# The rotary key's block of a streaming encoder step, computed from the unsplit input in column groups

## The chip, the cores and the metric

One core of a Trainium2 chip runs the whole program. The metric is the device time of one execution in microseconds; where several executions are given, the median counts. The engines are PE (TensorE, matmul), DVE (VectorE), ACT (ScalarE), POOL (GpSimd) and SP (which here only issues transfers). They run side by side and wait for each other by semaphores.

## The reference, cut to what matters

One layer of an encoder for 1024 prompt frames and 8 x 16 sample frames, 1152 together, with model width 1024. Everything is fp32. The change concerns the first projection alone:

```
h = rmsnorm(x, g_mix); z = h @ w_in
cq, ckv, kpe, rq, rk, rv, rg, sq, sk, sv = split(z)      # 256, 128, 32, 7 x 256 columns
q   = rmsnorm(cq, g_q_lora) @ w_q_up
ckv = rmsnorm(ckv, g_kv_lora)
kpe = rope(kpe, pos)                                      # the rotary key, 32 columns
... three kinds of attention, output projection, memory attention, ConvFFN, final rmsnorm
```

## The kernel before

Activations lie feature-major: 128 features on the partitions, 1152 frames along the free axis, in three chunks of 384 (`NCH` = 3). `w_in` is laid out as 18 blocks of 128 columns, each 128 x 8 x 128 in `wstream`. Four fifths of the program's matmuls are products in three parts: an fp32 operand is split into a rounded part and a remainder (`act_hi`, `act_lo`; `w_hi`, `w_lo`), both fp32r, and hi x hi, hi x lo and lo x hi are summed in PSUM. A block is thus 3 chunks x 8 feature blocks x 3 = 72 matmuls with 384 columns (`input_chunk`, `split_products`).

The blocks run in the order of `IN_ORDER`: n = 0 to 17 is the place, the list's entry the block. Blocks 0 and 1 (by place) run while x comes in. Block 2 follows, then blocks 3 to 6, each followed by a pair of the memory's key and value blocks (`memory_pair`); before pair 0, `memory_sums` sums the memory's squares, and ACT takes the root. Then come block 7, the retention with blocks 8 to 10 among its small matmuls, and blocks 11 to 17. Places 10, 11, 12, 13 hold the query latent (10, 11), the key latent (12) and **the rotary key (13)**. The rotary key has 32 columns; its block of 128 is [kpe, kpe with its halves swapped, kpe, swapped], so that one multiplication by cosines and sines and one addition rotate it later. Between blocks 11 and 15 stand normalisations: PE sums squares with fp32 matmuls against `ones` or `bd` (`sums`, three chunks of 512, 512 and 128 frames in banks 6 and 7 by turns), ACT takes the roots (`roots`), DVE takes reciprocals and multiplies (`normalise_heads`, `norm_latent`). Between them, in its fixed order, DVE evacuates the blocks out of PSUM and multiplies by 1/rms (`z_evacuate`):

```
z_evacuate(12)
normalise_heads(1, sumsq1)       # reciprocal L1627, multiplications L1629 and L1634
z_evacuate(13)
norm_latent(Z_CQ, 2, Q_CQ, "g_q")  # reciprocal L1523, two multiplications L1526
z_evacuate(14)
norm_latent(Z_CKV, 1, Q_CKV, "g_kv")
```

ACT's roots for the key latent (`Q_CKV`) write into the tile that `norm_latent` of the query latent reads, so they wait for its two multiplications (`lora_normed`). The third chunk of `sums(Q_CKV)` goes to the bank of the first, so PE waits there for the first of these roots (`sum_used`).

SP loads the weights in 26 slots into two buffers (`w_raw`). POOL splits each in two passes, `w_hi` (L895) and `w_lo` (L898), or `w_mem_hi` and `w_mem_lo` for the memory's blocks; a pass waits until PE has used the slot two before of its kind (`w_used`). Slots 0 to 3 are blocks 0 to 3, slots 4 and 5 the first memory pair, 6 is block 4, 7 and 8 the second pair, and so on; block 13 is slot 21, blocks 14, 15 and 16 are slots 22, 23 and 24. The memory's split parts (`w_mem_*`) and, on their other end, `rope_cos` and `rope_sin` lie where x_in, the unsplit input, lay before; so their writers wait until x has been split and squared.

Of the kernel before, what the change touches and what calls it, by code (L numbers as in the profile page):

```python
# [198 lines left out]


# [119 lines left out]
def build(nc, io):  # L320
    ctx = ExitStack()
    with ctx:
# [51 lines left out]
        sumsq = r("sumsq", [P, T])  # L374
        assert off_a - r.at >= 0
# [214 lines left out]
        new_done, new_ready, o_heads, o_sample = sem("new_done"), sem("new_ready"), sem("o_heads"), sem("o_sample")  # L590
# [114 lines left out]
        def _(sp):  # L705
# [22 lines left out]
            sp.dma_start(bd[:], io["bd"]).then_inc(consts_in, 16)  # L728

# [8 lines left out]
            for slot in range(2, W_OUT):  # L738
                if slot == 4:
                    sp.wait_ge(x_split, KB)  # L740
                    sp.wait_ge(x_summed, KB)
                    sp.dma_start(rope_cos[:], io["rope_ret"][0]).then_inc(rope_in, 16)
                    sp.dma_start(rope_sin[:], io["rope_ret"][1]).then_inc(rope_in, 16)
                if slot == 17:

                    sp.wait_ge(w_used, MEM_SLOT[7] + 1)
                    sp.wait_ge(mem_evac, 8)
                    for dst, src in ((ret_mask[:], io["ret_mask"]), (q_decay[:], io["q_decay"]),
                                     (k_decay[:], io["k_decay"][:, :, :, 0:2]), (s0[:], io["s0"]), (own[:], io["own"])):
                        sp.dma_start(dst, src).then_inc(ret_in, 16)  # L750
                if slot == 20:
                    sp.wait_ge(ret_state, NTILE)
                    sp.dma_start(io["o_state"], state[:]).then_inc(stored_state, 16)
                    sp.wait_ge(s0_new, 8)
                    sp.dma_start(io["o_s0"], s0[:]).then_inc(stored_s0, 16)
                if slot == W_OUT - 1:
                    sp.wait_ge(sum_used, Q_HEAD + 6)
                    sp.dma_start(hide[:], io["before"][:, 1]).then_inc(hide_in, 16)
                sp.wait_ge(w_split, slot - 1)
                load_weights(slot)  # L760
# [128 lines left out]
        def _(pool):  # L889
# [18 lines left out]

            for slot in range(2, 16):
                k = slot % 2  # L910
                pool.wait_ge(w_loaded[k], 16 * (slot // 2) + 16)
                if slot in MEM_SLOT:
                    j = MEM_SLOT.index(slot)
                    if j < 2:
                        pool.wait_ge(x_split, KB)
                        pool.wait_ge(x_summed, KB)
                    else:
                        pool.wait_ge(w_used, MEM_SLOT[j - 2] + 1)
                    split_memory(k, j % 2, slot - 1)
                else:  # L920
                    pool.wait_ge(w_used, IN_SLOT[IN_SLOT.index(slot) - 2] + 1)
                    split(k, slot - 1)
            with pool.Fori(8, W_OUT // 2) as i:
# [30 lines left out]
        def _(act):  # L954
# [43 lines left out]
            last.then_inc(m_rounded, 1)  # L998
            roots(Q_MEM, D, m_rstd, MEM)
# [240 lines left out]
            act.wait_ge(new_done, 1)  # L1240
            act.activation(ckv_new[:], bank[7][:, 0:P], ACT.Copy).then_inc(new_ready, 1)
# [797 lines left out]
        def _(pe):  # L2039
# [61 lines left out]
            def memory_values():  # L2101
                pe.wait_ge(mem_evac, 8)
                pe.wait_ge(consts_in, 48)
# [71 lines left out]

            input_block(2)
            for n in range(3, 7):
                input_block(n)
# [104 lines left out]
            for p, src in enumerate((square, square1)):  # L2283
                pe.wait_ge(head_squared, p + 1)
                sums(Q_HEAD + 3 * p, bd, src)
                input_block(12 + p)
            pe.wait_ge(lora_squared, 2)
            for n, b, at, w in sum_chunks(Q_CQ):
                pe.wait_ge(sum_used, n - 1)
                pe.matmul(bank[b][:, 0:w], ones[:], square[:, at:at + w], start=True, stop=False)  # L2290
                pe.matmul(bank[b][:, 0:w], ones[:], square2[:, at:at + w], start=False, stop=True).then_inc(sum_ready, 1)
            input_block(14)
# [226 lines left out]
            pe.transpose(bank[7][:, 0:P], z[:, Z_CKV, TP:T], ident[:]).then_inc(new_done, 1)  # L2519
# [6 lines left out]
            for n in range(1, DB + 2):  # L2526
# [19 lines left out]
                if n >= 2:  # L2546
                    b = n - 2
                    pe.wait_ge(o_evac, T_MLA_S + b)
                    if b == 0:
                        pe.wait_ge(new_ready, 1)  # L2550
# [400 lines left out]
```

## Time and profile before

| | |
|---|---|
| median of 3 executions | 1714.25 us (1713.03 to 1714.32) |
| the profiled execution | 1713.44 us, of it 1711.6 from first to last instruction |
| busy: PE, DVE, ACT, POOL | 1680.4, 1078.8, 537.6, 495.7 us |
| granted TensorE clock, mean | 0.999 of full |
| DMA, mean | 70 GB/s |

A busy time is the union of an engine's instructions in the span. PE's matmuls are pipelined, so that a record (0.34 us for 384 columns) is longer than the step to the next (0.17 us). A plain fp32 matmul stands in the trace as two records. The trace names tiles of PSUM `bank` (banks 4 to 7) or `scores` (banks 0 to 3).

### The profile page before, as it was taken

How to read it: one execution, taken by the hardware profiler on the slowest of the kernel's cores; microseconds unless marked ns; L12 is line 12 of the kernel's file. 1: busy time of each engine (PE TensorE's matmuls, PEld its weight loads, DVE VectorE, ACT ScalarE, POOL GpSimd, SP SyncE). 2: the span in 40 equal slices, each digit the busy share in tenths (PEclk: the TensorE clock that was granted, in tenths of full speed). 3: DMA queues.
4: the chain of work that ended last, by engine and by line, in shares of the span. 5: the costliest groups of instructions: out<-in, count | busy, mean ns of one | idle time of the engine just before them, and what ended most of it. 6: DMA issues, size and time to landing. Idle time of an engine off the chain costs nothing.

```text
span 1711.6 us, 26475 instructions
## 1 busy us (share of the span) xinstructions
PE 1680.4 (98%) x10481; PEld 1554.5 (91%) x10481; DVE 1078.8 (63%) x1437; ACT 537.6 (31%) x956; POOL 495.7 (29%) x221
## 2 busy tenths in 40 slices
PE   9999999999999999999999999999999999999997
PEld 8998799766666799998999999999999999999997
DVE  7774456796666655437677656565655656565568
ACT  6221211586665542115332120211202021120235
POOL 2682122000000214330234343333334333333431
PEclk9999999999999999999999999999999999999999
DMA  6221111411122314316211111111111111111113
GB/s 230 80 84 65 60 32 38 136 36 63 62 99 69 112 54 148 119 38 265 89 38 42 45 37 49 37 49 37 43 43 37 49 37 49 37 43 43 38 47 111
DMA packets 35293, 119.28 MB, mean 70 GB/s; under 512 B 5008, under 2 KB 8304, under 8 KB 32912
## 3 DMA queue, kind: packets, MB, share of 16 engines
q1 hardware_dynamic: 32912, 108.76, 19.4%
q10 hardware_dynamic: 2304, 9.44, 1.6%
q8 instruction: 56, 0.92, 0.2%
q14 instruction: 21, 0.17, 0.0%
HBM read 100.73 MB, written 15.17 MB: 68 GB/s over the span
## 4 chain that ended last, share of the span: by engine, by line
PE 92%; DVE 3%; ACT 2%; issue 1%; POOL 1%; DMA 0%; SPq 0%; DVEq 0%; ACTq 0%; POOLq 0%
PE scores L2044 36%; PE bank L2044 34%; PE scores L2315 3%; PE bank L2372 3%; PE scores L2140 2%; PE bank L2396 2%; PE bank L2053 1%; PE scores L2337 1%; PE scores L2062 1%; PE bank L2426 1%; PE bank L2430 1%; PE bank L2389 1%; PE bank L2666 1%; DVE kbuf L1691 1%; ACT m_prob L1307 0%
## 5 line engine op out<-in xcount | busy, mean ns | idle before, releaser
L895 POOL TENSOR_TENSOR w_hi<-w_raw,zero 128x1024 fp32r<-128x1024 f32 x96 | 187.4, 1952 | 1122.0 <-PE bank L2044 477.7
L2044 PE MATMUL scores<-act_hi,w_hi 128*128 128x384 f32 x944 | 318.3, 337 | 0.0
L2044 PE MATMUL scores<-act_lo,w_hi 128*128 128x384 f32 x944 | 317.2, 336 | 0.0
L2044 PE MATMUL scores<-act_hi,w_lo 128*128 128x384 f32 x944 | 317.2, 336 | 0.0
L898 POOL TENSOR_TENSOR w_lo<-w_raw,w_hi 128x1024 fp32r<-128x1024 f32 x96 | 252.8, 2634 | 7.6
L1972 DVE TENSOR_TENSOR x<-bank,x 128x384 f32<-128x384 f32 x216 | 120.5, 558 | 103.6 <-PE bank L2044 103.6
L2044 PE MATMUL bank<-act_hi,w_hi 128*128 128x384 f32 x544 | 183.4, 337 | 0.9 <-POOL w_lo L898 0.9
L2044 PE MATMUL bank<-act_hi,w_lo 128*128 128x384 f32 x544 | 182.8, 336 | 0.0
L2044 PE MATMUL bank<-act_lo,w_hi 128*128 128x384 f32 x544 | 182.8, 336 | 0.0
L2044 PEld LDWEIGHTS scores<-act_hi,w_hi 128*128 128x128 f32 x944 | 177.5, 188 | 0.4
L2044 PEld LDWEIGHTS scores<-act_lo,w_hi 128*128 128x128 f32 x944 | 177.5, 188 | 0.0
L2044 PEld LDWEIGHTS scores<-act_hi,w_lo 128*128 128x128 f32 x944 | 177.5, 188 | 0.0
L1946 DVE SCALAR_TENSOR_TENSOR conv<-ext,consts,conv 128x1168 f32<-128x1168 f32 x44 | 117.6, 2672 | 79.4 <-ACT conv L1361 79.4
L2044 PE MATMUL bank<-s_hi,w_hi 128*128 128x384 f32 (+2 forms) x454 | 153.0, 337 | 0.0
L2044 PE MATMUL bank<-s_lo,w_hi 128*128 128x384 f32 (+2 forms) x454 | 152.7, 336 | 0.0
L2044 PE MATMUL bank<-s_hi,w_lo 128*128 128x384 f32 (+2 forms) x454 | 152.6, 336 | 0.0
L1372 ACT ACTIVATE s_hi<-conv 128x1024 fp32r<-128x1024 f32 x20 | 21.2, 1060 | 344.1 <-DVE conv L1955 344.1
L2044 PEld LDWEIGHTS bank<-act_hi,w_hi 128*128 128x128 f32 x544 | 102.3, 188 | 1.5 <-POOL w_lo L898 1.2
L2044 PEld LDWEIGHTS bank<-act_lo,w_hi 128*128 128x128 f32 x544 | 102.3, 188 | 0.0
L2044 PEld LDWEIGHTS bank<-act_hi,w_lo 128*128 128x128 f32 x544 | 102.3, 188 | 0.0
L1948 DVE SCALAR_TENSOR_TENSOR conv<-ext,consts,conv 128x1168 f32<-128x1168 f32 x44 | 84.3, 1916 | 5.7 <-DVE conv L1946 3.0
L2044 PEld LDWEIGHTS bank<-s_hi,w_hi 128*128 128x128 f32 x454 | 85.3, 188 | 0.4
(383 smaller groups left out, 3118.5 us busy)
## 6 DMA issues: line engine op xcount, KB each, us to landing
w_raw<-wstream SPq DMA_DIRECT2D x106, 512.0 KB, 3.5
x_blk<-xT ACTq DMA_DIRECT2D x8, 576.0 KB, 4.6
x_mid<-x_blk ACTq DMA_DIRECT2D x8, 576.0 KB, 3.1
x<-x_mid SPq DMA_DIRECT2D x4, 1152.0 KB, 5.5
z<-cache_k SPq DMA_DIRECT2D x4, 1024.0 KB, 5.3
z<-cache_v SPq DMA_DIRECT2D x4, 1024.0 KB, 7.2
mk_c<-mk_c SPq DMA_DIRECT2D x4, 1024.0 KB, 12.3
mv_c<-mv_c SPq DMA_DIRECT2D x4, 1024.0 KB, 14.6
```

What stands on the lines that cost most here:

```text
L895: pool.tensor_tensor(w_hi[:, k], w_raw[:, k], zero[:].unsqueeze(2).to_broadcast([P, KB, P]), ALU.add).then_inc(w_rounded, 1)
L898: pool.tensor_tensor(w_lo[:, k], w_raw[:, k], w_hi[:, k].bitcast(F32), ALU.subtract).then_inc(w_split, 1)
L1372: act.activation(dst[:, 0:TP], conv[:, 0, 0:TP], ACT.Copy)
L1691: own_v(dve.tensor_tensor_scan(keep[:, ::-1], keep[:, ::-1], ones[:, 0:1].to_broadcast([P, w]), 1.0, ALU.mult, ALU.mult))
L1946: own_v(dve.scalar_tensor_tensor(c, ext[:, ab, 1:EXT - 1], conv_tap(m + NFF * ab, 1), c, ALU.mult, ALU.add))
L1948: dve.scalar_tensor_tensor(c, ext[:, ab, 2:EXT], conv_tap(m + NFF * ab, 2), c, ALU.mult, ALU.add).then_inc(conv_done, 1)
L1972: dve.tensor_tensor(x[:, m, frames(c)], bank[6 + q % 2][:, 0:CH], x[:, m, frames(c)], ALU.add).then_inc(d_evac, 1)
L2044: mm = pe.matmul(out, w[:, k, at + kb], x(kb), start=first and kb == 0 and n == 0, stop=last and kb == n_kb - 1 and n == 2)
L2140: mm = pe.matmul(bank[c][:, 0:CH], w[:, 0, kb], x[:, at, frames(c)], start=i == 0 and n == 0, stop=i == KB - 1 and n == 2)
L2315: mm = pe.matmul(S[hh][:, at:end], q_pass[i % 2][:, hh, tile(j)], k_pass[i % 2][:, hh, at - first:end - first], start=True, stop=True)
L2372: mm = pe.transpose(bank[4 + g % 2][:, tile(b)], taken(t, hh)[:, tile(4 * k + b)], ident[:])
L2396: mm = pe.matmul(bank[6][64 * hh:64 * hh + 64, tile(n)], v, probT[:, t % 2, hh, at + P * b:at + P * b + P], start=b == 0, stop=b == j)
```

## The change

The rotary key's 32 columns are no longer a block of 72 fp32r products at place 13. Early in the program, behind block 2 (the third block), PE computes them from `x_in`, the unsplit input, in plain fp32, with g_mix multiplied into the weights `kpe_w` (a new DMA of 32 of the block's 128 columns, and a new pass of POOL). The 8 feature blocks go by turns to four column groups, that is, to four groups of 32 output partitions, so a bank holds four partial sums of two products each: 3 chunks x 8 = 24 matmuls with 32 output rows and 384 columns (`rotary_key_products`). ACT copies the partials to SBUF (`kpe_part`). Within block 3, three matmuls with a stacked identity add the four partials of each chunk (`rotary_key_sums`), and ACT copies the sum (`kpe_raw`). At the place of block 13, three matmuls with K = 32 and the matrix [I, swap, I, swap] spread it to 128 rows (`rotary_key_block`). ACT builds that matrix (`kpe_sum`) from `ident` in 24 small copies.

Because x_in is read later now, the memory's first weight splits on POOL and, on SP's queue, the loads of `rope_cos`, `rope_sin` and what follows them (slot 5 on; before, slot 4 on) wait for the products (`side_done`). Slot 21, block 13's weights, is still loaded and split; the last spreading matmul releases it. At block 13's old place in the loop over p, nothing runs for p = 1. The diff, cut:

```
+KPE_BLOCK = 3
+N_KPE = IN_ORDER.index(KPE_BLOCK)
+KPE_BANKS = (0, 1, 5)
...
+        kpe_w = Region(at_square - ROW - 4096, 1024)("kpe_w", [P, KB, ROPE])
+        kpe_sum = r("kpe_sum", [P, P])
+        kpe_raw = r("kpe_raw", [P, CH])
+        kpe_part = square
...
             sp.dma_start(bd[:], io["bd"]).then_inc(consts_in, 16)
+            kpe_columns = io["wstream"][B_IN + KPE_BLOCK].rearrange("p (r n) -> p r n", r=KB)[:, :, 0:ROPE]
+            sp.dma_start(kpe_w[:], kpe_columns).then_inc(consts_in, 16)
...
-                if slot == 4:
+                if slot == 5:
                     sp.wait_ge(x_split, KB)
                     sp.wait_ge(x_summed, KB)
+                    sp.wait_ge(side_done, NCH)
...
+            def rotary_key_weights():
+                pool.wait_ge(consts_in, 64)
+                pool.tensor_tensor(kpe_w[:], kpe_w[:], const("g_mix", 0, KB).unsqueeze(2).to_broadcast([P, KB, ROPE]),
+                                   ALU.mult).then_inc(zero_set, 1)
...
                     if j < 2:
                         pool.wait_ge(x_split, KB)
                         pool.wait_ge(x_summed, KB)
+                        pool.wait_ge(side_done, NCH)
...
             last.then_inc(m_rounded, 1)
+            act.wait_ge(consts_in, 64)
+            half = ROPE // 2
+            for g in range(4):
+                rows = slice(ROPE * g, ROPE * g + ROPE)
+                for at in (0, 64):
+                    for to, first, width in ((0, 0, ROPE), (ROPE, half, half), (ROPE + half, 0, half)):
+                        last = act.activation(kpe_sum[rows, at + to:at + to + width],
+                                              ident[rows, ROPE * g + first:ROPE * g + first + width], ACT.Copy)
+            last.then_inc(side_ready, 1)
+            for c in range(NCH):
+                act.wait_ge(side_done, c + 1)
+                act.activation(kpe_part[:, frames(c)], bank[KPE_BANKS[c]][:, 0:CH], ACT.Copy).then_inc(side_ready, 1)
+            act.wait_ge(side_done, NCH + 1)
+            act.activation(kpe_raw[0:ROPE * NCH], bank[0][0:ROPE * NCH, 0:CH], ACT.Copy).then_inc(side_ready, 1)
             roots(Q_MEM, D, m_rstd, MEM)
...
+            def rotary_key_products():
+                pe.wait_ge(zero_set, 2)
+                pe.wait_ge(g_evac, NCH * 2)
+                for c in range(NCH):
+                    for kb in range(KB):
+                        rows = slice(ROPE * (kb % 4), ROPE * (kb % 4) + ROPE)
+                        mm = pe.matmul(bank[KPE_BANKS[c]][rows, 0:CH], kpe_w[:, kb], x_in[:, kb, frames(c)], start=kb < 4,
+                                       stop=kb >= 4)
+                    mm.then_inc(side_done, 1)
+            def rotary_key_sums():
+                pe.wait_ge(side_ready, NCH + 1)
+                for c in range(NCH):
+                    mm = pe.matmul(bank[0][ROPE * c:ROPE * c + ROPE, 0:CH], kpe_sum[:, 0:ROPE], kpe_part[:, frames(c)],
+                                   start=True, stop=True)
+                mm.then_inc(side_done, 1)
+            def rotary_key_block():
+                pe.wait_ge(g_evac, NCH * N_KPE - NCH)
+                for c in range(NCH):
+                    rows = slice(ROPE * c, ROPE * c + ROPE)
+                    mm = pe.matmul(bank[in_bank(N_KPE, c)][:, 0:CH], kpe_sum[rows], kpe_raw[rows], start=True, stop=True)
+                    mm.then_inc(g_done if c < NCH - 1 else w_used, 1)
             input_block(2)
+            rotary_key_products()
...
                 sums(Q_HEAD + 3 * p, bd, src)
-                input_block(12 + p)
+                if p == 0:
+                    input_block(12)
             pe.wait_ge(lora_squared, 2)
...
+            rotary_key_block()
             input_block(14)
```

On PE, behind block 2, the order in the changed kernel is this (L2077 is a product of a block, L2216 one of `rotary_key_products`; each row is one matmul or a run of equal ones):

```order
L2077 MATMUL scores<-act_hi,w_lo 128x384
L2216 MATMUL scores<-x_in,kpe_w 32x384 [waits g_evac,zero_set]
L2216 MATMUL scores<-x_in,kpe_w 32x384 x15
L2216 MATMUL bank<-x_in,kpe_w 32x384 x8
L2077 MATMUL scores<-act_hi,w_hi 128x384 [waits g_evac,w_split]
```

In the kernel before, the first and the last of these rows stand next to each other: the 24 products came in between block 2 and block 3.

On PE, behind the sums of the second heads (L2053, three chunks against `bd`), the kernel before has block 13, 72 products from this place on (L2044, the first of them):

```order
L2053 MATMUL bank<-square_91,bd 128x512 [waits sum_used,head_squared]
L2053 MATMUL bank<-square_91,bd 128x512 [waits sum_used]
L2053 MATMUL bank<-square_91,bd 128x128 [waits sum_used]
L2044 MATMUL scores<-act_hi,w_hi 128x384 [waits g_evac,w_split]
L2044 MATMUL scores<-act_lo,w_hi 128x384
L2044 MATMUL scores<-act_hi,w_lo 128x384
```

and behind the last of the 72, the query latent's sums against `ones` (L2290 and L2291, the two feature blocks of each chunk), and then block 14:

```order
L2044 MATMUL bank<-act_lo,w_hi 128x384
L2044 MATMUL bank<-act_hi,w_lo 128x384
L2290 MATMUL bank<-square,ones 128x512 [waits sum_used,lora_squared]
L2291 MATMUL bank<-square_93,ones 128x512
L2290 MATMUL bank<-square,ones 128x512 [waits sum_used]
L2291 MATMUL bank<-square_93,ones 128x512
L2290 MATMUL bank<-square,ones 128x128 [waits sum_used]
L2291 MATMUL bank<-square_93,ones 128x128
L2044 MATMUL scores<-act_hi,w_hi 128x384 [waits g_evac,w_split]
```

In the changed kernel the whole stretch is this (the heads' sums are L2086, the query latent's L2359 and L2360, the spreading products L2233, and L2077 is the first product of block 14):

```order
L2086 MATMUL bank<-square_94,bd 128x512 [waits sum_used,head_squared]
L2086 MATMUL bank<-square_94,bd 128x512 [waits sum_used]
L2086 MATMUL bank<-square_94,bd 128x128 [waits sum_used]
L2359 MATMUL bank<-square,ones 128x512 [waits sum_used,lora_squared]
L2360 MATMUL bank<-square_96,ones 128x512
L2359 MATMUL bank<-square,ones 128x512 [waits sum_used]
L2360 MATMUL bank<-square_96,ones 128x512
L2359 MATMUL bank<-square,ones 128x128 [waits sum_used]
L2360 MATMUL bank<-square_96,ones 128x128
L2233 MATMUL scores<-kpe_raw,kpe_sum 128x384 [waits g_evac]
L2233 MATMUL bank<-kpe_raw,kpe_sum 128x384 x2
L2077 MATMUL scores<-act_hi,w_hi 128x384 [waits g_evac,w_split]
```

The 72 products are gone from between the two groups of sums, so that both stand next to each other, and the three spreading products stand behind the second group, ahead of block 14.

## Rows read from the trace of the kernel before

**Rows 1.** The page: the chain that ended last, its share by engine.

```profile
PE 92%; DVE 3%; ACT 2%; issue 1%; POOL 1%; DMA 0%; SPq 0%; DVEq 0%; ACTq 0%; POOLq 0%
```

**Rows 2.** The chain in order of time, 200 to 320: start, us, what.

```profile
239.39 2.12 PE bank L2053 x6
...
254.00 0.86 PE bank L2290 x2
...
257.87 12.48 PE scores L2044 x72
270.36 2.19 PE bank L2053 x6
```

**Rows 3.** PE's timeline, 195 to 198: start, us, engine, line, operation, tiles, records.

```profile
195.09 0.34 PE L2044 MATMUL scores<-act_hi,w_lo 128*128 128x384 f32 x1
195.36 1.07 PE L2212 MATMUL bank<-s,q_dec 128*32 128x256 f32 x16
196.36 0.48 PE L2226 MATMUL scores<-v_own,kd_tok 32*128 32x256 f32 x2
...
197.44 0.44 PE L2266 MATMUL bank<-kept,rv_tok 128*64 128x128 f32 x4
```

**Rows 4.** POOL's timeline, 22 to 125; in brackets idle time and its releaser.

```profile
37.66 1.89 POOL L895 TENSOR_TENSOR w_hi<-w_raw,zero 128x1024 fp32r<-128x1024 f32 x1
39.63 2.40 POOL L898 TENSOR_TENSOR w_lo<-w_raw,w_hi 128x1024 fp32r<-128x1024 f32 x1
...
67.29 1.89 POOL L903 TENSOR_TENSOR w_mem_hi<-w_raw,zero 128x1024 fp32r<-128x1024 f32 x1 [10.70 <-PE bank L2044]
```

**Rows 5.** DMA issues, 0 to 60: count, KB each, us to landing.

```profile
w_raw<-wstream SPq DMA_DIRECT2D x7, 512.0 KB, 3.5
...
rope_sin<-rope_ret SPq DMA_DIRECT2D x1, 576.0 KB, 4.7
```

**Rows 6.** ACT's timeline, 36 to 64 and 240 to 273.

```profile
37.94 3.30 ACT L997 ACTIVATE m_hi<-m_in,consts 128x256 fp32r<-128x256 f32 x8
...
63.47 0.47 ACT L961 ACTIVATE m_rstd<-bank,eps 128x256 f32<-128x256 f32 x1 [22.22 <-PE bank L2088]
...
240.28 0.69 ACT L961 ACTIVATE sumsq<-bank,eps 128x512 f32<-128x512 f32 x1 [11.75 <-PE bank L2053]
...
241.98 1.17 ACT L1047 ACTIVATE square<-z 128x1152 f32<-128x1152 f32 x1
...
271.31 1.75 ACT L961 ACTIVATE sumsq<-bank,eps 128x512 f32<-128x512 f32 x3 [11.84 <-PE bank L2053]
```

**Rows 7.** DVE's timeline, 240 to 273.

```profile
242.12 7.35 DVE L1627 RECIPROCAL sumsq<-sumsq 128x1152 f32<-128x1152 f32 x1 [2.14 <-ACT sumsq L961]
249.51 1.42 DVE L1629 SCALAR_TENSOR_TENSOR z<-z,consts,sumsq 128x1152 f32<-128x1152 f32 x1
...
252.24 0.55 DVE L1494 TENSOR_TENSOR z<-scores,rstd 128x384 f32<-128x384 f32 x1
...
265.83 2.75 DVE L1526 SCALAR_TENSOR_TENSOR z<-z,consts,sumsq 128x1152 f32<-128x1152 f32 x2
```

**Rows 8.** POOL's and DVE's timelines, 93 to 103.

```profile
95.46 3.01 POOL L895 TENSOR_TENSOR w_hi<-w_raw,zero 128x1024 fp32r<-128x1024 f32 x1
98.55 3.40 POOL L898 TENSOR_TENSOR w_lo<-w_raw,w_hi 128x1024 fp32r<-128x1024 f32 x1
...
96.64 3.05 DVE L1516 SCALAR_TENSOR_TENSOR square<-square,rope_sin 128x1152 f32<-128x1152 f32 x1
```

**Rows 9.** PE's timeline from 0; windows: stretch, engines' busy us, clock, DMA, GB/s.

```profile
1.08 5.36 PE L2110 MATMUL bank<-ones 128*128 128x128 f32 x32 [1.08 <-DVE eps L1420]
...
12.39 0.44 PE L2062 MATMUL scores<-act_hi,w_hi 128*128 128x384 f32 x1 [1.69 <-DVE act_lo L1447]
...
1703.00:1707.00 4.00, 0.00 (x0) 0.00 (x0) 3.50 (x7) 0.43 (x1) 0.00 (x0) 1.00 0.54 197
1707.00:1708.00 1.00, 0.00 (x0) 0.00 (x0) 1.00 (x4) 0.00 (x0) 0.00 (x0) 0.77 0.35 122
```

More of the change, by code:

```diff
@@ L589, in build @@
         bands_in, cache_in = sem("bands_in"), sem("cache_in")
-        new_done, new_ready, o_heads, o_sample = sem("new_done"), sem("new_ready"), sem("o_heads"), sem("o_sample")
+        side_done, side_ready, o_heads, o_sample = sem("side_done"), sem("side_ready"), sem("o_heads"), sem("o_sample")
         rows_zero, rows_ready = sem("rows_zero"), sem("rows_ready")
@@ L922, in _ @@
                     split(k, slot - 1)
+                if slot == 2:
+                    rotary_key_weights()
             with pool.Fori(8, W_OUT // 2) as i:
@@ L1238, in _ @@
                     evacuate_chunk(*chunk)
-            act.wait_ge(new_done, 1)
-            act.activation(ckv_new[:], bank[7][:, 0:P], ACT.Copy).then_inc(new_ready, 1)
+            act.wait_ge(side_done, NCH + 2)
+            act.activation(ckv_new[:], bank[7][:, 0:P], ACT.Copy).then_inc(side_ready, 1)
             def copy_group(g, of, first, w):
@@ L2102, in memory_values @@
                 pe.wait_ge(mem_evac, 8)
-                pe.wait_ge(consts_in, 48)
+                pe.wait_ge(consts_in, 64)
                 for t in range(2):
@@ L2174, in input_block @@
                     input_chunk(n, c)
+            def rotary_key_products():
[19 more added lines that the diff above has]
+                    mm.then_inc(g_done if c < NCH - 1 else w_used, 1)
             input_block(2)
+            rotary_key_products()
             for n in range(3, 7):
-                input_block(n)
+                if n == 3:
+                    input_chunk(3, 0)
+                    input_chunk(3, 1)
+                    rotary_key_sums()
+                    input_chunk(3, 2)
+                else:
+                    pe.wait_ge(side_ready, NCH + 2)
+                    input_block(n)
                 if n == 3:
@@ L2518, in _ @@
             pe.wait_ge(kv_evac, evacuated(NP - 1, NCK - 1, "act"))
-            pe.transpose(bank[7][:, 0:P], z[:, Z_CKV, TP:T], ident[:]).then_inc(new_done, 1)
+            pe.transpose(bank[7][:, 0:P], z[:, Z_CKV, TP:T], ident[:]).then_inc(side_done, 1)
             def mixed_row(i, chunks=range(NCH)):
@@ L2549, in _ @@
                     if b == 0:
-                        pe.wait_ge(new_ready, 1)
+                        pe.wait_ge(side_ready, NCH + 3)
                     for copier in ("act", "dve"):
```

## The prediction

> **What bounds the kernel now.** I read the chain of waits first: 92% of it is PE [rows 1], so the change counts where PE's order changes. From 239 to 272 us the chain in order of time is gapless PE: sums, block, sums, block [rows 2]. A block of 72 fp32r products is 12.48 us there, 0.173 each. An fp32 matmul leaves two records; with 512 columns it costs 0.86 us, so with 384 a record costs 0.32. Then I read the other engines beside it. DVE is nearly as full there, with serial chains: a reciprocal of 7.35 us, then multiplications [rows 7]. PE's blocks are the cover under which these run. That is what the reader is to see: the removed block covers something.
>
> Times below are those of the trace before; a shift common to all engines is added at the end.
>
> **Early stage: what is added.** Column groups first. The eight fp32 matmuls of `carried_products` (K=128, 32 output rows, four groups, 256 columns) occupy 195.36 to 196.36 [rows 3]. One after another, 16 records at 0.215 would take 3.4 us; four abreast, 0.86. The row says four abreast, plus some 0.1 to enter (0.27 where steps are 0.17) and 0.25 to leave. So 24 products with 384 columns: six waves x 2 x 0.32 = 3.85, plus 0.35: **4.2 us**. The three sums: one wave, 0.64 + 0.35 = **1.0**. The bounds are 0.2 below that and, in turn, 15.4 + 1.9.
>
> The Trainium skill (TensorE: Matmul & The Clock Gate, Measured speedup vs the span model) gives three column tiles only 2.38 times the speed of one. By that efficiency the products would cost about 0.8 us more, an estimate from that page; the eight matmuls here show no such loss, and the sum goes by them.
>
> Both lie on PE's own path, so all behind block 3 is **5.2 us** later, if nothing else is late. What else moves:
> - kpe_w's DMA (128 KB, small pieces) stands ahead of slot 2's on SP's queue. Nearest row: 512 KB land in 3.5 us [rows 5]. Pool needs slot 2 at about 33.3 and kpe_w at 37.66. Both were issued before 14 us, so I take it as hidden; were it not, each microsecond past 33.3 would be paid by block 2, which follows slot 2's split at 37.7.
> - Pool's added multiply is a quarter of a 1.89 us pass [rows 4]: 0.5 us ahead of slot 3's split, which then ends near 42.6. Block 3 wants it at 37.7 + 12.5 + 4.2 = 54.4. Hidden.
> - ACT's 24 small copies start at 41.2. Even at m_hi's 0.41 each [rows 6] they end at 51.1, before the first partial at 51.7. The memory root, at 63.47 now, queues behind the copies of the partials and of their sum (ended by 64.2) and is wanted 5.2 later. Hidden.
> - Slot 4's split waits for the products (54.5) instead of starting at 42, and rope_cos, rope_sin and slot 5's load wait for them on SP. Pool splits slot 4 until 58.9. Slot 5 is third in a queue that landed rope_sin 4.7 us after issue and a slot in 3.5 [rows 5]: landed at 60.5 to 62, split by 66.4. Slot 6 by 70.7. PE wants them at 69.2 (root's end plus 5.2), 72.1 and 75.0. After that Pool waits for memory pair 0 as before (67.29, after 10.70 idle [rows 4]), 5.2 us later like all else. The cover is some 4 us; if every pass of Pool were stretched as in [rows 8] it would be gone, at 1 to 3 us.
>
> **Late stage: what is removed.** Block 13 goes, 12.48. The spreading products are one wave in row groups: the eight at 196.36 take 1.08 for two waves of 0.43 [rows 3], so 0.64 + 0.35 = **1.0**. PE alone would gain 12.5 - 5.2 - 1.0 = 6.3 us. But:
> 1. The sums ahead of block 13 end at 241.5 [rows 2]. Those of the query latent now follow at once and need ACT's square, done at 243.15 [rows 6]. PE idles 1.7, runs them in 3.9 to 247.1, spreads until 248.2, runs block 14 to 260.7.
> 2. DVE's order is unchanged: reciprocal from 242.12, two multiplications, evacuation 13, reciprocal, two multiplications in 2.75 [rows 7]. Undisturbed they end at 252.3 + 1.4 + 7.4 + 2.8 = 263.9. The third chunk of the next sums waits for ACT's root (0.69 [rows 6]), and the root for these multiplications, because it overwrites what they read. PE would stand from 262.5 to 264.65.
> 3. Pool disturbs them. Pool's pass from 95.46 is 3.01 us instead of 1.89 [rows 8], DVE's multiplication issued at 96.64 ends 1.22 us after that pass, and Pool's next ends 2.26 after DVE: ops with two SBUF operands alternate with Pool's passes. In the kernel before, Pool split behind the sums, while DVE was in a reciprocal, which kept its 7.35. Now Pool gets slot 23 when the spread releases block 13's weights: w_hi 248.35 to 250.25. DVE's first multiplication waits for it and ends at 251.5; Pool's w_lo ends at 253.7; the second multiplication at 254.9. Evacuation to 256.3, reciprocal to 263.6. There slot 24's w_lo (released by block 14's end, 263 to 265.4) is in the way: first multiplication 266.6, second 268.0. Root 268.7. In the trace before the root's first chunk ended at 272.0 [rows 6] and block 15 began at 272.55 [rows 2]; now it begins at 269.2: gain **3.35**. Without the first collision the second would still end the chain at 267.6. Bounds of the root's end: 264.65 (no collision) and 269.
>
> The Trainium skill (SBUF — State Buffer, SBUF: two separate sides) calls the port that DVE's second operand and Pool share an exclusive lock, whose loser blocks. By that rule a collision costs DVE what is left of Pool's pass; the 1.22 us agree, and the sum above would be 4 us lower where the rule did not hold.
>
> So of the 11.5 us that PE gains late, 8 go into waits. Block 15's evacuation ends near 283.4, before the first scores need it at 285.8; I see no further loss. Net 5.2 - 3.35 = **+1.85 us**.
>
> 4. PE stands still from 262.6 to 268.7, 6.1 us. The longest gap near the start is 1.69 us, and no stretch after it shows less than the full clock. At the end the clock is full for some 4.5 us after the last matmul and falls to half (1.2 GHz) between 1707 and 1708 [rows 9]. 6.1 us is longer than the one pause that brought it down. Price: at the start 32 records of 128 columns take 5.36 us [rows 9]; at the full clock's 0.11 (a quarter of 0.43) they would take 3.5 + 0.2. So **1.7 us**, bounds 0 and 3.
>
> **Sum.** 5.2 - 3.35 + 1.7 = +3.6 us (3.55). On the profiled execution's 1713.4 that is 1717.0. That run lies 0.8 below the median 1714.25 of the three shown, so **1717.9** against the median, +0.21%. What a measurement can tell from no change is 0.2%, 3.4 us: the forecast lies on that edge.
>
> **Rivals.**
> - *The clock holds* (the pause is shorter, or does not bring it down): +1.85, 1716.1. For: the trace has one fall only. Against: 6.1 us is beyond it.
> - *No Pool collision*: block 15 begins at 265.2, stage gain 7.35, net -2.15: 1712.1; the pause is 2.1 us, too short for the clock by [rows 9]. This is the other side: not slower. It decides when the multiplications end before 266.1. Against it: [rows 8].
> - *PE's full gain*: 1714.25 - 6.3 = 1707.9. DVE's chain, 21 us long undisturbed, would have to fit under one block; [rows 7] all but exclude it.
> - *Late memory weights*: slots 4 to 6 push memory pair 0 or block 4 by 2 us: 1720.
> - *Groups run in turn*: +13, 1731. Rows 3 speak against it.
>
> **Chances.** Forecast 0.52, its own range 1716.2 to 1719.6; clock holds 0.20; no collision 0.13; full gain or most of it 0.05; late weights 0.07; in turn 0.03. Faster: the full gain and a part of no collision, 0.08. Within: clock holds, most of no collision, nearly half of the forecast (a clock price under 1.6), 0.48. Slower: the rest, 0.44. The range goes from the no-collision case, 1712.0, to just above late weights, 1720.2; outside lie the full gain, the groups in turn and tails.
>
> **What would show it.** Right: products of about 4 us near 50; memory pair 0 near 69.2 without a wait for Pool; a wait of 1.7 us for ACT's square behind the late sums; DVE's multiplications behind the heads' reciprocal at 2 to 3.4 us instead of 1.4, and one more so behind the next reciprocal; a PE pause of about 6 us ahead of the last 128 columns of the latent sums, released by ACT's root; a granted clock below full behind it. Wrong: multiplications at 1.4 us, a pause under 3 us, or PE waiting for Pool between 54 and 90 us.

## The result, and the profile after

The changed kernel takes **1718.62 us** (median of 7 executions, 1717.01 to 1721.82), the kernel before 1713.40 (7, 1712.38 to 1714.46). The ratio is 1.0032, with an interval of 1.0023 to 1.0042: 5.2 us or 0.3% slower. The forecast was 1717.9, +3.6. The profiled execution is 1718.64 us, 1716.8 of it from first to last instruction; the mean granted clock is 0.996. PE is busy for 1680.5 us, as long as before (1680.4): what the block gave back at full clock was used up by the new products and by matmuls at half the clock.

Where the 5.2 us come from is read by laying the two PE timelines over each other. Each row is the start of the same matmul in both traces:

| PE's matmul | before | after | shift | change of the shift |
|---|---|---|---|---|
| last rows of x, blocks 0 and 1 | 12.39 | 11.27 | -1.12 | -1.12 |
| memory pair 0 | 64.04 | 68.17 | +4.13 | **+5.25**, the early stage |
| block 15, first chunk | 272.30 | 272.12 | -0.18 | **-4.31**, the late stage |
| block 15, second chunk | 276.55 | 277.93 | +1.38 | **+1.56**, half clock |
| past values, sample attention | 585.96 | 587.66 | +1.70 | +0.32 |
| second group of latent probabilities | 591.40 | 596.63 | +5.23 | **+3.53**, near 590 |

Behind that the shift stays at 5.2. The first row is no part of the change: PE's first wait for x, 1.69 us in [rows 9], is 0.46 here, and every trace of another kernel below has this row 0.3 to 1.0 us earlier than the kernel before, also the one in which only POOL's program is another (0.87).

The late stage, in the chain in order of time (start, us, what; it answers [rows 2]):

```profile
243.52 1.73 PE bank L2086 x4
...
246.25 7.36 DVE sumsq L1660
253.64 1.43 DVE z L1662
255.09 2.93 DVE z L1667
258.03 1.40 DVE z L1527 x3
259.42 7.27 DVE sumsq L1556
266.78 1.27 issue
268.05 3.06 DVE z L1559
271.14 0.70 ACT sumsq L980
271.88 0.57 PE bank L2086 x2
272.45 5.64 PE scores L2077 x24
```

Before, this stretch was gapless PE. Now the chain runs through DVE for 25 us: the removed block was the cover. PE's own timeline there, with idle time and releaser in brackets:

```profile
247.32 1.19 PE L2359 MATMUL bank<-square,ones 128*128 128x512 f32 x2 [1.68 <-ACT square L1080]
248.31 1.92 PE L2360 MATMUL bank<-square,ones 128*128 128x512 f32 x2
...
271.88 0.57 PE L2086 MATMUL bank<-square,ones 128*128 128x128 f32 x2 [3.45 <-ACT sumsq L980]
272.12 0.65 PE L2077 MATMUL scores<-act_hi,w_hi 128*128 128x384 f32 x1
272.57 0.52 PE L2077 MATMUL scores<-act_lo,w_hi 128*128 128x384 f32 x1
```

The two records of L2360 with 512 columns take 1.92 us, where those of L2359, begun at full clock, take 1.19; a product of block 15 takes 0.52 in place of 0.34. The windows (stretch, us, busy time of PE, PEld, DVE, ACT and POOL, granted clock, DMA share, GB/s) show the clock:

```profile
244.00:248.00 4.00, 2.32 (x7) 0.92 (x6) 1.86 (x2) 2.69 (x4) 3.85 (x2) 1.00 0.00 0
248.00:252.00 4.00, 4.00 (x7) 1.59 (x6) 4.00 (x1) 0.69 (x1) 0.00 (x0) 0.57 0.49 147
268.00:272.00 4.00, 0.55 (x2) 0.13 (x2) 3.99 (x4) 0.86 (x2) 3.92 (x2) 1.00 0.00 0
272.00:276.00 4.00, 4.00 (x15) 4.00 (x16) 3.88 (x6) 0.77 (x2) 1.32 (x1) 0.57 0.00 0
592.00:596.00 4.00, 3.57 (x8) 1.77 (x10) 0.72 (x2) 1.03 (x4) 0.00 (x0) 0.63 0.24 92
```

It falls three times, behind the two pauses of the late stage and near 592. POOL's timeline answers [rows 8]: the split of slot 23 lies on DVE's two multiplications, that of slot 24 on the next pair.

```profile
254.24 2.58 POOL L906 TENSOR_TENSOR w_hi<-w_raw,zero 128x1024 fp32r<-128x1024 f32 x1 [6.31 <-PE bank L2233]
256.89 3.41 POOL L909 TENSOR_TENSOR w_lo<-w_raw,w_hi 128x1024 fp32r<-128x1024 f32 x1
266.79 3.10 POOL L906 TENSOR_TENSOR w_hi<-w_raw,zero 128x1024 fp32r<-128x1024 f32 x1 [6.49 <-PE scores L2077]
```

The loss near 590 was in no step of the forecast. There, in the attention of the samples, DVE multiplies probabilities by 1/sum while POOL splits the output projection's first weights. POOL's last pass and DVE's multiplication, in the kernel before:

```profile
586.33 2.68 POOL L898 TENSOR_TENSOR w_lo<-w_raw,w_hi 128x1024 fp32r<-128x1024 f32 x1
...
586.25 0.55 DVE L1823 TENSOR_SCALAR prob<-prob,row_sum 128x640 f32<-128x640 f32 x1
```

and in the changed one, with PE behind them:

```profile
587.69 2.36 POOL L909 TENSOR_TENSOR w_lo<-w_raw,w_hi 128x1024 fp32r<-128x1024 f32 x1
...
587.95 2.44 DVE L1856 TENSOR_SCALAR prob<-prob,row_sum 128x640 f32<-128x640 f32 x1
...
590.45 0.77 PE L2612 MATMUL bank<-ident,prob 128*128 128x128 f32 x5 [1.44 <-DVE prob L1856]
592.43 1.55 PE L2529 MATMUL scores<-lat_k,q_abs 128*128 128x512 f32 x2 [1.22 <-ACT prob L1224]
593.77 0.63 PE L2529 MATMUL scores<-z,q_abs 128*128 128x128 f32 x2
594.34 2.36 PE L2535 MATMUL scores<-z,q_pe 64*128 64x512 f32 x8
```

Before, DVE came 0.08 us ahead of POOL and was done in 0.55. After, POOL came 0.26 ahead and DVE was done 0.34 behind POOL's end, at 590.39. PE pauses twice, and the eight records of L2535, which took 1.35 us before, take 2.36 at the low clock.

### The profile page after: what moved, and what is told of

It is laid out like the page before. It is cut to its first block, busy times and chain, and to the rows that moved or that the text cites. A ratio compares the mean times of both kernels' runs of the same rounds, so it can differ in the third digit from the quotient of the medians.

```text
span 1716.8 us, 26483 instructions
## 1 busy us (share of the span) xinstructions
PE 1680.5 (98%) x10469; PEld 1547.7 (90%) x10469; DVE 1075.4 (63%) x1437; ACT 542.6 (32%) x984; POOL 498.5 (29%) x222
## 4 chain that ended last, share of the span: by engine, by line
PE 90%; DVE 4%; ACT 2%; issue 1%; DMA 1%; SPq 1%; POOL 1%; DVEq 0%; ACTq 0%; POOLq 0%
PE scores L2077 35%; PE bank L2077 34%; PE scores L2385 3%; PE bank L2442 2%; PE scores L2173 2%; PE bank L2466 2%; PE scores L2095 1%; PE bank L2496 1%; PE bank L2086 1%; PE bank L2500 1%; DMA o_skv<-z 1%; PE scores L2407 1%; PE bank L2459 1%; PE bank L2736 1%; ACT m_prob L1340 0%
## 5 line engine op out<-in xcount | busy, mean ns | idle before, releaser
L2077 PE MATMUL scores<-act_hi,w_hi 128*128 128x384 f32 x936 | 316.5, 338 | 0.0
L2077 PE MATMUL scores<-act_lo,w_hi 128*128 128x384 f32 x936 | 315.1, 337 | 0.0
L2077 PE MATMUL scores<-act_hi,w_lo 128*128 128x384 f32 x936 | 315.1, 337 | 0.0
L2077 PE MATMUL bank<-act_hi,w_hi 128*128 128x384 f32 x528 | 178.1, 337 | 0.9 <-POOL w_lo L909 0.9
L2077 PEld LDWEIGHTS scores<-act_hi,w_hi 128*128 128x128 f32 x936 | 176.5, 189 | 1.5 <-issue 1.2
L2077 PE MATMUL bank<-act_hi,w_lo 128*128 128x384 f32 x528 | 177.4, 336 | 0.0
L2077 PE MATMUL bank<-act_lo,w_hi 128*128 128x384 f32 x528 | 177.4, 336 | 0.0
L2077 PEld LDWEIGHTS scores<-act_lo,w_hi 128*128 128x128 f32 x936 | 176.6, 189 | 0.0
L2077 PEld LDWEIGHTS scores<-act_hi,w_lo 128*128 128x128 f32 x936 | 176.4, 189 | 0.0
L2077 PE MATMUL bank<-s_hi,w_hi 128*128 128x384 f32 (+2 forms) x454 | 153.0, 337 | 0.0
L2077 PE MATMUL bank<-s_lo,w_hi 128*128 128x384 f32 (+2 forms) x454 | 152.7, 336 | 0.0
L2077 PE MATMUL bank<-s_hi,w_lo 128*128 128x384 f32 (+2 forms) x454 | 152.6, 336 | 0.0
L2077 PEld LDWEIGHTS bank<-act_hi,w_hi 128*128 128x128 f32 x528 | 99.3, 188 | 2.1 <-POOL w_lo L909 1.2
L2077 PEld LDWEIGHTS bank<-act_lo,w_hi 128*128 128x128 f32 x528 | 99.3, 188 | 0.0
L2077 PEld LDWEIGHTS bank<-act_hi,w_lo 128*128 128x128 f32 x528 | 99.3, 188 | 0.0
L2077 PEld LDWEIGHTS bank<-s_hi,w_hi 128*128 128x128 f32 x454 | 85.3, 188 | 0.4
```

Of the source, the lines that this page charges most:

```text
L2077: mm = pe.matmul(out, w[:, k, at + kb], x(kb), start=first and kb == 0 and n == 0, stop=last and kb == n_kb - 1 and n == 2)
```

## The experiments

**The early part alone**: block 13 is back.

```
-                if p == 0:
-                    input_block(12)
+                input_block(12 + p)
...
-            rotary_key_block()
             input_block(14)
```

> The fp32 products, their sums, ACT's copies and the later loads as in the changed kernel, but block 13 computed in full again at its old place; the spreading products are left out and the early sums are not used. My reading: everything behind block 3 is 5.2 us later than in the kernel before and nothing is given back, so +5.2 us, about 1718.6 us; around 240 to 275 us of the trace no pause of PE over 1 us and the full clock. Rival, that the late stage is what loses and the early products are partly hidden: clearly less than +5, 1716 or below. Apart from both, the multiplication of probabilities by 1/sum on DVE near 588 us can meet one of Pool's passes and then costs 3 to 4 us more.

Measured: 1723.21 us (median of 5, 1720.28 to 1725.43), 1.0057 of the kernel before (1.0043 to 1.0071), +10.5 against that run's 1712.70. Up to memory pair 0 its trace gains 5.21 us (the shift goes from -0.31 to +4.90) and keeps them past block 17, so the early stage's price is as forecast, and the late stage with block 13 loses nothing. The trace is of the slowest of the five executions (1725.43), so what follows adds up to more than the 10.5. The rest comes later, and the expectation named only the meeting near 590: the shift grows by 1.5 us between 328 and 336, by 0.65 near 452 and by some 4.9 near 596, where the multiplication took 2.43 us and the clock fell behind it (0.50 between 600 and 604). Near 452 PE waits 0.58 us for the load of `cache_v`, which landed 8.5 us after its issue, and 7.3 after it in the kernel before:

```profile
452.73 1.94 PE L2422 MATMUL scores<-z,sb_rows 128*64 128x512 f32 x8 [0.58 <-DMA z<-cache_v]
```

Between 328 and 336 the clock falls behind pauses of 0.93, 0.99 and 1.26 us that stand in the kernel before in the same lengths:

```profile
328.00:332.00 4.00, 1.75 (x12) 1.39 (x12) 3.62 (x5) 4.00 (x7) 0.00 (x0) 0.90 1.00 344
332.00:336.00 4.00, 4.00 (x19) 2.09 (x16) 3.93 (x6) 0.85 (x4) 0.00 (x0) 0.68 1.00 403
```

**The late part alone**: the early products, their sums and ACT's copies of them, the column DMA, POOL's added pass and the waits for `side_done` on POOL and SP are taken out, and `kpe_raw` is filled from other data.

```
             input_block(2)
-            rotary_key_products()
...
-                if slot == 2:
-                    rotary_key_weights()
...
-            act.activation(kpe_raw[0:ROPE * NCH], bank[0][0:ROPE * NCH, 0:CH], ACT.Copy).then_inc(side_ready, 1)
+            act.activation(kpe_raw[0:ROPE * NCH, 0:MEM], m_in[0:ROPE * NCH, 0], ACT.Copy)
```

> Block 13 is replaced by the spreading products as in the changed kernel, but the early products, their sums, the column DMA and Pool's extra pass are left out (the spreading products read a tile of other data), and the memory's loads and splits wait as in the kernel before. My reading: from the two traces block 15 starts 4.3 us earlier against what stands ahead of it, and a stretch at half the clock behind the pause of PE costs 1.6: net -2.7 us, about 1710.7 us. With -4.3 alone (the clock's price is not real) 1709.1. If all of the block were gained, -11.5 us, 1702. Apart from these, the meeting of DVE and Pool near 588 us may add 3 to 4 us.

Measured: 1711.65 us (11, 1710.60 to 1713.67), 0.9994 (0.9985 to 1.0003), -1.05. This trace took the forecast's course almost to the tenth:

```profile
248.66 2.01 DVE L1653 SCALAR_TENSOR_TENSOR z<-z,consts,sumsq 128x1152 f32<-128x1152 f32 x1
250.71 3.44 DVE L1658 TENSOR_TENSOR z<-z 128x1152 f32<-128x1152 f32 x1
255.47 7.34 DVE L1547 RECIPROCAL sumsq<-sumsq 128x1152 f32<-128x1152 f32 x1
262.84 4.12 DVE L1550 SCALAR_TENSOR_TENSOR z<-z,consts,sumsq 128x1152 f32<-128x1152 f32 x2
```

The pause is 5.99 us, block 15 begins 3.23 us earlier against what stands ahead of it, and the half clock then takes 2.02. So the late stage has two courses. If the clock falls already behind the first wait of 1.68 us (the changed kernel's trace and three below with the same late stage), PE is slower, POOL's split of slot 23 comes later against DVE, and the first multiplication escapes it (1.42 us in place of 2.01): -4.3 and +1.6. If it does not (here, and in two traces below: two passes near 590, and all products in one group), -3.2 and +2.0. My -2.7 was worked out from the first course; this trace's sum is -3.23 + 2.02 = -1.2.

**POOL's splits kept away from DVE**: slots 22 to 25 leave the loop, and two of them wait.

```
...
+                if slot == 23:
+                    pool.wait_ge(ret_done, 2)
+                if slot == 24:
+                    pool.wait_ge(lora_normed, 2)
...
```

> The changed kernel with Pool's splits of slots 23 and 24 (blocks 15 and 16) made to wait: slot 23 for DVE's second multiplication behind the heads' reciprocal, slot 24 for the query latent's two multiplications. My reading: the collisions go, DVE's two multiplications take 1.42 and 1.4 us (1.43 and 2.93 in the changed kernel) and the query latent's pair 2.8 (4.38), so ACT's root ends 3.1 us earlier, PE's pause ahead of the last 128 columns of the latent sums shrinks from 3.45 us to below 0.6, the clock stays full behind it: 4.5 to 5 us faster than the changed kernel, about 1713.9 us. Rival, that the pause does not hang on these collisions but on the length of DVE's chain alone: less than 1 us faster, 1718 us.

Measured: 1713.81 us (11, 1711.83 to 1715.56), 1.0008 (0.9999 to 1.0017): 0.24% faster than the changed kernel by the ratios, 4.1 us. DVE's multiplications and the key latent's sums in it:

```profile
253.82 1.42 DVE L1671 SCALAR_TENSOR_TENSOR z<-z,consts,sumsq 128x1152 f32<-128x1152 f32 x1
255.28 1.36 DVE L1676 TENSOR_TENSOR z<-z 128x1152 f32<-128x1152 f32 x1
...
265.33 2.75 DVE L1568 SCALAR_TENSOR_TENSOR z<-z,consts,sumsq 128x1152 f32<-128x1152 f32 x2
...
268.85 0.49 PE L2095 MATMUL bank<-square,ones 128*128 128x128 f32 x2 [0.24 <-ACT sumsq L989]
```

All at their undisturbed length, and the pause of 3.45 us is 0.24. The clock fell behind the first wait here too (0.61 between 248 and 252), so the two traces compare: the collisions made the pause, and the rival falls. The meeting near 590 stays (2.43 us in this trace), but without a fall of the clock.

**The key latent's roots in another tile**, so that they wait for `ret_done` and not for the query latent's multiplications.

```
-            act.wait_ge(lora_normed, 2)
-            roots(Q_CKV, KVL, sumsq)
+            act.wait_ge(ret_done, 2)
+            roots(Q_CKV, KVL, sumsq1)
...
```

> The changed kernel, but ACT's roots of the key latent go into the tile of the second heads' roots, which is free by then, in place of the tile that the query latent's multiplications still read; its reciprocal and multiplication use that tile. PE's third chunk of latent sums then no longer waits for DVE. My reading: the pause of 3.45 us at 268 goes, block 15 begins 3.3 us earlier and at full clock (another 1.6); but the first scores then wait for DVE's evacuation of block 15, whose chain is as long as before, so that they begin near 286.8 us in place of 290.6: 3.5 to 4 us faster than the changed kernel, about 1714.9 us. Rival, that DVE's chain through the evacuations sets the scores' start fully: no gain but the clock, 1717 us.

Measured: 1718.54 us (6, 1715.90 to 1721.14), 1.0028 (1.0016 to 1.0040): no gain that can be told. The pause at 268 is gone, as expected, and stands 20 us later, ahead of the first scores and longer than I worked out:

```profile
288.47 1.13 PE L2408 MATMUL scores<-z 64*128 64x512 f32 x4 [2.62 <-DVE z L1532]
```

The key latent's multiplication, now under another of POOL's splits, took 2.76 us in place of 1.42, the clock fell behind the new pause (0.72 between 288 and 292), and at 295 the shift against before is +0.93. The first scores begin 2.0 us earlier than in the changed kernel's trace (288.47 against 290.51), and the clock takes 1.6 of it back; a second fall, between 328 and 332, takes 1.5 more. The rival is right that PE waits for DVE's chain, at one place or the other; that nothing is gained is not shown apart from these falls.

**POOL's loop later near 590**, by one small pass and then by two.

```
             pool.wait_ge(p_ready, N_ITEMS)
+            for dst, src in ((ident_r, ident), (hide_r, hide)):
+                pool.tensor_tensor(dst[:], src[:], zero[:].to_broadcast([P, P]), ALU.add)
```

> The changed kernel with one more small pass on Pool (128 x 128, a rounding that was done before, done again) ahead of the loop that splits the output projection's weights, which starts at about 581 us. In the changed kernel's trace Pool's second w_lo pass begins 0.26 us ahead of DVE's multiplication of probabilities by 1/sum, which then takes 2.44 us in place of 0.55; in the trace before it begins 0.08 us behind it. My reading: with Pool some 0.3 to 0.5 us later the multiplication comes first again, it takes about 0.55 us, PE's pauses of 1.44 and 1.22 us near 590 and the half clock behind them go, and the kernel is 3 to 4 us faster than the changed one: about 1714.9 us. Rival, that the loss near 590 comes from the change itself and not from this meeting: no change, 1718.6 us.

Measured with one (on `hide_r` alone): 1718.63 us (5, 1718.36 to 1719.90). A miss of the means: the pass ran in the time that POOL's loop needed anyway to begin, w_hi came at 0.44 us instead of 0.33, and w_lo still met DVE (2.54 us).

> The changed kernel with two small Pool passes (0.4 us each, rounded copies made a second time) ahead of the output projection's weight loop. With one such pass Pool's loop began only 0.11 us later behind DVE's last probabilities (0.44 us in place of 0.33) and still its second w_lo pass came ahead of DVE's multiplication near 588 us. My reading: with two it begins near 0.84 us, DVE's multiplication finds Pool in w_hi, waits some 0.2 us and takes 0.8 us or less in place of 2.44; the two pauses near 590 and the half clock behind them go: 3 to 4 us faster than the changed kernel, about 1714.9 us. Rival, that the loss near 590 has another cause: no change, 1718.6 us.

Measured with two: 1716.21 us (11, 1714.93 to 1718.22), 1.0018 (1.0009 to 1.0027). The multiplication comes ahead of w_lo and takes 0.55 us:

```profile
589.37 0.55 DVE L1858 TENSOR_SCALAR prob<-prob,row_sum 128x640 f32<-128x640 f32 x1
...
589.58 2.55 POOL L909 TENSOR_TENSOR w_lo<-w_raw,w_hi 128x1024 fp32r<-128x1024 f32 x1
```

The shift of 3.10 us at block 15's second chunk is 3.14 at the end: nothing is lost near 590. That the gain is 2.4 us and not 3.7 lies in the late stage, which went the other course in this trace:

```profile
272.94 0.58 PE L2088 MATMUL bank<-square,ones 128*128 128x128 f32 x1 [5.99 <-ACT sumsq L982]
```

**The kernel before with another program on POOL alone.**

```
+                        pool.wait_ge(x_loaded[4], 16)
...
+                if slot == 2:
+                    pool.wait_ge(consts_in, 48)
+                    gain = const("g_mix", 0, KB).unsqueeze(2).to_broadcast([P, KB, ROPE])
+                    pool.tensor_tensor(kpe_w[:], gain, gain, ALU.mult)
```

> The kernel before, with nothing changed but Pool's program: one more small pass (128 x 256, of constants, read by nobody) behind slot 2's split, with its wait, and one wait more (met long before) ahead of each of the memory's first splits, as many as the changed kernel adds there. My reading of the loss near 590: in all traces without the added pass Pool's loop of the output projection began 0.67 us behind DVE's last probabilities, in all with it 0.33, and with 0.33 its second w_lo pass meets DVE's multiplication. So here the start moves to 0.33, the multiplication takes 2.4 us, and the kernel is 2 to 4 us slower than before: about 1715.5 us. Rival, that the meeting belongs to the rest of the change or to chance: 1713 us, as before, and 0.67.

Measured: 1715.92 us (11, 1714.33 to 1717.88), 1.0017 (1.0008 to 1.0026), +2.8. Its trace is the kernel before's up to 586 us (shift -0.87, the start) and then this, POOL's loop 0.33 us behind DVE's last probabilities and its w_lo 0.27 ahead of the multiplication:

```profile
585.09 2.35 POOL L899 TENSOR_TENSOR w_lo<-w_raw,w_hi 128x1024 fp32r<-128x1024 f32 x1
...
585.36 2.43 DVE L1829 TENSOR_SCALAR prob<-prob,row_sum 128x640 f32<-128x640 f32 x1
```

So the loss near 590 needs nothing of the rotary key. It is shown to come from POOL's program being another one. The traces also part it in two. The meeting itself costs 1.9 us: that is all in the gated kernel's trace and in the one with the products in pairs, where the clock stays full. A fall of the clock behind it adds 1.6 us in the changed kernel's trace and 2.9 here, where the clock stays low for longer (0.65 between 588 and 592, 0.50 between 592 and 596).

**The changed kernel with the early weights' gain on ACT** in place of POOL's added pass.

```
-                if slot == 2:
-                    rotary_key_weights()
...
+            for kb in range(KB):
+                last = act.activation(kpe_w[:, kb], kpe_w[:, kb], ACT.Copy, scale=const("g_mix", kb))
             last.then_inc(side_ready, 1)
...
```

> The changed kernel with the multiplication of the early weights by g_mix on ACT (eight small activations behind the spreading matrix) in place of Pool's added pass. My reading: Pool's loop of the output projection begins 0.67 us behind DVE's last probabilities as in the kernel before, DVE's multiplication near 588 us comes first and takes 0.55 us, and the loss of 1.9 to 3.9 us near 590 goes: about 1715.5 us (the late stage as in the changed kernel). Rival: 0.33 us and 1718.6 us as the changed kernel.

Measured: 1719.15 us (5, 1717.06 to 1722.11), 1.0034 (1.0021 to 1.0048), and POOL's loop again begins 0.33 us behind DVE's last probabilities. This is the rival's outcome: it is not the pass as such. Only the kernel before and the late part alone, which have POOL's old program, began the loop at 0.67 us; without added passes at that place every other trace began at 0.33. All those with 0.33 have an added wait ahead of each of the memory's first splits, and those with 0.67 do not; POOL's old program with these waits alone was not run. What in the program sets the start is open.

**How the early products run**: the two products of a column group next to each other, and all in one group.

```
-                    for kb in range(KB):
+                    for kb in (0, 4, 1, 5, 2, 6, 3, 7):
```

> The changed kernel with the same 24 early products in another order: the two products of one column group stand next to each other (feature blocks 0, 4, 1, 5, 2, 6, 3, 7 in place of 0 to 7). If four groups work abreast because neighbours in the queue belong to different groups, the second product of a pair waits for the first, and with it all behind it: five steps of two records of 0.32 us each for a bank in place of two, some 9.5 us in place of 4.0 for all. Rival, that the order does not matter: 4.0 us.

```
-                        rows = slice(ROPE * (kb % 4), ROPE * (kb % 4) + ROPE)
-                        mm = pe.matmul(bank[KPE_BANKS[c]][rows, 0:CH], kpe_w[:, kb], x_in[:, kb, frames(c)], start=kb < 4,
-                                       stop=kb >= 4)
+                        rows = slice(0, ROPE)
+                        mm = pe.matmul(bank[KPE_BANKS[c]][rows, 0:CH], kpe_w[:, kb], x_in[:, kb, frames(c)], start=kb == 0,
+                                       stop=kb == KB - 1)
```

> The changed kernel with all 24 early products in one column group (output rows 0 to 31), summed there over all eight feature blocks; the other three groups of the bank hold old values, so the rotary key that comes out is another. If the products cost a quarter because four groups work abreast, they now run in turn: 48 records of 0.32 us, 15.4 us in place of 4.0, and the time is some 11 us longer. Rival, that a product of 32 output rows is cheap by itself (the order of the groups did not matter): 4.0 us.

Measured, one execution each: 1716.92 and 1730.41 us. The products in pairs, from 49.56 to 53.7:

```profile
49.56 2.82 PE L2216 MATMUL scores<-x_in,kpe_w 128*32 128x384 f32 x32
52.17 1.53 PE L2216 MATMUL bank<-x_in,kpe_w 128*32 128x384 f32 x16
```

and in one group, from 49.96 to 65.6:

```profile
49.96 10.51 PE L2216 MATMUL scores<-x_in,kpe_w 128*32 128x384 f32 x32
60.30 5.32 PE L2216 MATMUL bank<-x_in,kpe_w 128*32 128x384 f32 x16
```

To the start of the next matmul it is 15.6 us in one group against 4.0 in the changed kernel (49.37 to 53.38) and 4.1 in pairs (49.56 to 53.62): the four groups do run abreast. But pairs of one group in the queue cost nothing that can be told; other orders were not run.

**All repairs together**: POOL gated, the roots in the other tile, two small passes near 590, and the spreading products ahead of the query latent's sums.

```
...
+            rotary_key_block()
             pe.wait_ge(lora_squared, 2)
...
-            rotary_key_block()
             input_block(14)
```

> All repairs together on the changed kernel: Pool's splits of slots 23 and 24 gated, the key latent's roots in the other tile, the two small Pool passes ahead of the output projection's weights, and the spreading products ahead of the query latent's sums, where PE waited 1.68 us for ACT's square. My reading: PE's wait there shrinks to some 0.6 us and the clock holds, block 15 begins near 266.1 us of the trace, the first scores near 283.8 us (behind DVE's evacuation of block 15), 2.2 us ahead of the gated version's 286.0, and nothing is lost near 590: about 1708.5 us, 4 us faster than the kernel before. Rival, that DVE's chain alone counts: as the gated version without its losses near 590, about 1710.5 us.

Measured: **1708.17 us** (7, 1707.77 to 1710.23), 0.9974 (0.9963 to 0.9985): 0.26% faster than the kernel before and 0.6% than the changed one. The two waits that are left, on PE:

```profile
247.43 1.13 PE L2372 MATMUL bank<-square,ones 128*128 128x512 f32 x2 [0.83 <-ACT square L1091]
...
283.71 1.13 PE L2419 MATMUL scores<-z 64*128 64x512 f32 x4 [0.82 <-DVE z L1543]
```

The first scores begin 5.41 us earlier than before (289.12 there), of it 0.97 at the start, the clock stays full, and the shift is kept to the end. What each repair gives within the whole was not run.

## Why the prediction came out as it did

- **Early stage, +5.2**: held, 5.25 (products 4.0, sums 0.8, the rest their edges). One group costs 15.6, as the bound in turn said (15.4). The Trainium skill (TensorE: Matmul & The Clock Gate, Measured speedup vs the span model) has 2.38 times for three column tiles; here four gave 15.6 / 4.0 = 3.9 times, and the measurement decides. The estimate that the forecast worked out from that page should have been 1.0 us, not 0.8 (3.85 us divided by 2.38 / 3 is 4.85); its sum does not use it.
- **What else moves early, hidden**: held; memory pair 0 waits 0.61 us as before, and PE waits for POOL nowhere between 54 and 90 us.
- **Late stage, 3.35 gained**: the mechanism held: the wait of 1.68 us for ACT's square (forecast 1.7), both collisions, and, with POOL gated, the pause gone. Its size held to 0.1 where the clock stayed up behind the first wait (3.23, with all multiplications longer as forecast). In the changed kernel's trace it was 4.31: the clock fell there already, and of the first two multiplications only one was hit (1.42 and 2.93 us). Four traces with that fall gained about 4.3, three without it about 3.25. One reading beside it was loose: in the kernel before, slot 23's split (254.14 to 258.47) lay mostly in idle time of DVE, not in a reciprocal; nothing in the sum hangs on it.
- **The pause of 6.1 us and the clock, +1.7**: 5.99 us and 2.0 in that course, 3.45 and 1.56 in the other. What failed is the reasoning beside it, that the start's 1.69 us without a fall makes so short a pause harmless: 1.68 us brought a fall in six traces.
- **"I see no further loss"** behind block 15: this is the step that failed. Some 3.5 us were lost near 590, where POOL's loop began 0.34 us sooner against DVE and its pass came first (1.9 for the meeting, 1.6 for the clock behind it). The forecast's own terms, in its own course, come to 5.25 - 3.23 + 2.02 = +4.0 against +3.6. In the changed kernel's trace they come to 5.25 - 4.31 + 1.56 = +2.5; the start (-1.1), the drift up to 586 (+0.3) and the loss near 590 (+3.5) make up the 5.2. So the time came out close in part because the loss that was missing was set off by the start and by the other course.
- **The rivals**: without the collisions -2.15 us was worked out; gated it is +1.1 (1713.81 against 1712.70), with 1.9 of the loss near 590 still in its trace. The late stage alone gained 7.5 there (shift +4.29 at memory pair 0, -3.21 at block 15), where that rival had 7.35; its trace is of an execution of 1712.10. PE's full gain, -6.3, would need DVE's chain out of the way; with all repairs it is -4.8 (1708.17 against 1712.92). Late memory weights and groups run in turn did not occur.
- The Trainium skill (SBUF — State Buffer, SBUF: two separate sides) has an exclusive lock on the ports that DVE and POOL share, which a DVE operation takes when it has two inputs in SBUF or runs in a two-port mode. The 2.44 us near 590, with DVE done 0.34 behind POOL's pass, agree with a lock; the multiplication there has one tensor and a scalar per partition as inputs, and no run here shows its mode.

## What to carry to other kernels

A block that is taken out of PE's order is worth its full time only if nothing ran under it: list what the other engines do beneath it, and repair their chain along with the cut. Moving a wait to another place gained nothing that could be told here, since the chain that sets it kept its length; taking POOL's passes off DVE's chain gained 4.1 us. Where two engines meet within a few tenths of a microsecond far behind an edit, a small change of one program can decide who comes first, so such a place is better ordered by a wait or a pad than left to chance.

## What the runs showed that I had not expected

- Pauses of 0.93, 0.99 and 1.26 us brought the clock down in two traces (0.68 and 0.66 in the 4 us around 330) and left it at full in all others. One of 1.68 us did so in six traces of the same stretch and not in three others. So a pause of a given length had no fixed price; a fall that PE had to pay for cost 1.5 to 3.1 us. The Trainium skill (TensorE: Matmul & The Clock Gate, What's actually happening) says that the low clock at a kernel's start differs between runs of one kernel. The traces here show the like for pauses in mid-kernel, though of kernels that differ elsewhere; what decides is not shown.
- A change of POOL's program near 40 us moved the start of its loop at 580 us by 0.34 us and cost the kernel before 2.8 us.
- Two matmuls of one column group next to each other in the queue ran as fast as alternating ones, 4.1 us for 24 against 4.0.
